# Reordering the hand-written step list of the attention phase in a two-layer decoder step

## The chip, the cores and the metric

The kernel runs as one program on the 8 cores of one Trainium2 chip. Each core has its own slice of the batch and the cores do not talk to each other. The metric is the device time of the slowest core in microseconds. Three executions were timed before the change: 1827.12, 1937.83 and 2057.27 us, median 1937.83. The execution that the profiler recorded took 1830.04 us; the span of its slowest core, core 0, is 1828.5 us, and the other cores lie between 1811.9 and 1825.0 us. Every time below is one of the profiled execution.

## The reference, cut to what matters

One step of a decoder with two layers. The attention half of a layer, on which all of the change works, and the norm that opens the other half:

```python
h = _rmsnorm(x, p['g_attn']) * (1 + sc_a) + sh_a
q, k, v, zu, zv = jnp.split(h @ p['w_in'], IN_SPLITS, axis=-1)
q = _rope(_rmsnorm(q...)); k = _rope(_rmsnorm(k...))
a_out = attend(q, k, v, p['sinks'])            # window of 128, softmax with sinks
u  = gelu(zu)
vg = _layernorm(gelu(zv), ln_g, ln_b)          # 4 groups of 128 channels
s_out = u * (causal w_s @ vg + b_s)            # the gating
x = x + g_a * (concat(a_out, s_out) @ p['w_out'])
h = _rmsnorm(x, p['g_ffn']) * (1 + sc_f) + sh_f
hu = h @ p['w_ffn_in']                         # then conv of width 3, SiLU gate, down projection
x = x + g_f * ((silu(gate) * up) @ p['w_ffn_out'])
```

Each core has 19 blocks of 128 prompt positions and one block of 128 sample rows (16 sequences of 8 positions).

## The kernel before, in words

x stays in on-chip memory, transposed (channels on partitions). A layer is an attention phase and an FFN phase, with a meeting of all engines between them.

**Tiles and blocks.** The 20 columns of 128 positions are blocks B0 to B19, two to a tile (T0 to T9); B19 is the sample block. Layer 0 works on B0 to B19, layer 1 on B1 to B19, where T9 holds B19 alone.

**The step list.** The function `layer_flow` (L105 on) writes the order of the attention phase down as one list of steps (kind, tile or block, argument). Each of the five engines walks the same list and emits its own part of a step, so moving a step moves its instructions on every engine that has some. There is no scheduler: an engine takes its instructions in this order, and each waits for semaphores. The steps with their engines:

- `sq`, `nrm`, `xr`, `h`: the norm of a tile's x. ScalarE squares (L749), TensorE sums with a matrix of ones, ScalarE takes the root (L755, L756), VectorE multiplies x by it (L987), ScalarE scales and shifts (L773). The tile worked on is two or three ahead.
- `zv`, `u`: gate projections on TensorE, gelu on ScalarE (L780, L785), which loads a function table (L780), and the exponential behind it loads the other one (L801).
- `lnst`, `lnr`, `xh`: layer norm of the gate values. VectorE gathers statistics (L1003, L1009), ScalarE takes the root (`lnr`, L794, L795), VectorE applies it in eight instructions a tile (`xh`, L1016), GpSimd multiplies by the gain (L1226).
- `qkv`, `ss`, `qn`, `rope`, `tqk`: projection of the block two ahead, its norm per head (VectorE L1031 and L1036, ScalarE L820 and L821), rotary on GpSimd (L1205 to L1213), transposition on TensorE (L543) and its copy by ScalarE (L827).
- `sc` 0 and 1: scores against the previous and the own block on TensorE (L557, L569), exponentials on ScalarE (L801). Both use the same PSUM pair, so the second `sc` of TensorE waits for the first exponential.
- `pv`, `on`, `to`: probabilities times values, the division by the denominator (VectorE L1022 to L1027), transposition and copy (ScalarE L837). In the sample block `pv` has two parts on TensorE: the product, and a transposition of what ScalarE copied out (L599).
- `z`: the gating matmul (L605, L613) and the product with u on VectorE (L1048), called the gate product below.
- `wo` 0 to 3 and `xadd` 0 to 3: the output projection of the tile before, a quarter a time on TensorE, and the addition to x on VectorE (L1058; L1063 and L1064 for sample rows).
- `mod` (layer 0 only): two chunks of the modulation vector, whose weights GpSimd loads two chunks ahead (L1171).

**The ring.** `nrm`, `fnrm`, `zv`, `u`, `tqk`, `wo` and `mod` share two PSUM banks in turn. `ring_free` makes each wait until the one two places before it in the list has been read out: for a `wo` that is its `xadd`, for a `tqk` ScalarE's copy, for a `mod` VectorE's addition.

**The end of the phase.** In the last two blocks the first norm of the FFN is made in two halves: `fsq` squares (ScalarE L714), `fnrm` sums and takes the root (L722, L723), `fx` 0 to 3 and `fh` 0 to 3 (and 4 to 7 for the second half) multiply on VectorE (L919) and scale and shift on ScalarE (L731). `fclose` saves the last columns for the FFN passes. `fw` makes GpSimd issue the loads of the first four chunks of `w_ffn_in` (L1144). In the list before, all eight `fx`/`fh` of a half stand together at the end of their block:

```python
if ending >= 0:
    steps += [(k, first, 4 * ending + j) for j in range(4) for k in ("fx", "fh")]
```

Of the kernel before, what the change touches and what calls it, by code (L numbers as in the profile page):

```python
# [93 lines left out]
def layer_flow(l):  # L94
    cols = list(range(l, 20))
    tiles = [Tile(l, i, cols[2 * i:2 * i + 2]) for i in range(10)]
    blks = [B for T in tiles for B in T.blks]
    mods = [Chunks(i) for i in range(16)] if l == 0 else []
# [10 lines left out]
    first = ffn_passes(l)[0]  # L109
# [3 lines left out]
    steps = gelus(tiles[0]) if l == 1 else front[0] + gelus(tiles[0]) + front[1]  # L113
# [6 lines left out]
    for i, B in enumerate(blks):  # L120
        T, attn = B.T, not B.kv_only
        opens, last = B is T.blks[0], B is T.blks[-1]
        ending = i - len(blks) + 2
        before, after, after2, after3 = (tile(T.idx + k) for k in (-1, 1, 2, 3))
        proj = blks[i + 2] if i + 2 < len(blks) else None
        pairs = [] if before is None else ([0, 1, 2, 3] if len(T.blks) == 1 else [2 * B.b, 2 * B.b + 1])
# [2 lines left out]
        if opens:  # L129
# [3 lines left out]
            if after:  # L133
                steps += [("lnst", after.full[0], 0)]
            steps += xs[4:5] + gl[3:4] + xs[6:7]
        if ending == 0:
            steps += [("fw", first, 0)]
        if ending >= 0:
            steps += [("fsq", first, ending)]
        steps += [("sc", B, 0)] if attn else []  # L140
        steps += [("wo", before, p) for p in h1]
        steps += [("sc", B, 1)] if attn else []
        steps += xs[5:6]
        steps += [("xadd", before, p) for p in h1]
        steps += [("qkv", proj, 0)] if proj else []
        if last and after3:
            steps += [("sq", after3, 0)]

        for C in mods[2 * i - 2:2 * i] if 1 <= i < 3 else mods[i + 1:i + 2] if i >= 3 else []:
            steps += [("mod", C, 0)]  # L150
        steps += [("fnrm", first, ending)] if ending >= 0 else []
        steps += [("pv", B, 0)] if attn else []
        steps += xs[7:8]
        steps += [("tqk", blks[i + 1], 0)] if i + 1 < len(blks) else []
        steps += [("on", B, 0)] if attn else []
        steps += [("ss", proj, 0)] if proj else []
        steps += [("wo", before, p) for p in h2]
        steps += [("qn", proj, 0), ("rope", proj, 0)] if proj else []
        if opens and after:
            steps += [("lnst", X, 0) for X in after.full[1:]] + [("lnr", after, 0)]  # L160
        steps += [("to", B, 0)] if attn else []
        steps += [("xadd", before, p) for p in h2]
        if last and after3:
            steps += [("nrm", after3, 0)]
        if opens and after:
            steps += [("xh", X, 0) for X in after.full]
        steps += [("z", B, 0)] if attn else []
        if ending >= 0:
            steps += [(k, first, 4 * ending + j) for j in range(4) for k in ("fx", "fh")]
    steps += [("fclose", first, 0)]  # L170
    for p in range(4):
        steps += [("wo", tiles[-1], p), ("xadd", tiles[-1], p)]
    return tiles, blks, pre, steps


# [35 lines left out]
def build_nc(values):  # L211
# [10 lines left out]
    with st:  # L222
# [8 lines left out]
        idf = sb("idf", [128, 128])  # L231
# [195 lines left out]
        def _(e):  # L427
# [42 lines left out]
            def attention(l, steps):  # L470
                tiles, blks = plans[l][0:2]
                for kind, X, arg in steps:
# [98 lines left out]
                    elif kind == "pv":  # L571
# [13 lines left out]
                        else:  # L585
                            e.wait_ge(*VC_IN.at(l))
                            e.wait_ge(*POOL_ONES.at((l, "vc")))
                            for kv in range(2):
# [7 lines left out]
                            e.wait_ge(*ACT_OS.at(l))
                            for kv in range(2):
                                for h in range(4):
                                    ins = e.transpose(PV[:, kv, h * 65:h * 65 + 65], oS[0:65, kv, h * 128:h * 128 + 128], idf[0:65, 0:65])  # L599
                            ins.then_inc(*PE_OT.up(l))  # L600
# [900 lines left out]
```

## Time and profile before

| what | value |
|---|---|
| timed executions | 1827.12, 1937.83, 2057.27 us |
| profiled execution | 1830.04 us, its span 1828.5 us |
| TensorE (PE) busy | 1605.5 us, 88% |
| VectorE (DVE) busy | 1150.0 us, 63% |
| ScalarE (ACT) busy | 995.2 us, 54% |
| GpSimd (POOL) busy | 620.2 us, 34% |
| chain that ended last | PE 66%, ACT 9%, DMA 8%, DVE 7% |

The attention phase of layer 0 runs to about 407 us, that of layer 1 from about 985 to 1314 us; the FFN phases fill the rest. Busy time tells how much of the span an engine worked. The chain of waits goes back from the last instruction to whatever released each one; only time on it can shorten the run. "[x <-E]" behind an instruction is the time for which its engine sat idle before it and the engine whose event ended that.

### The profile page before, as it was taken

Reading aid. Unit: us, or ns where it says so; the run is one execution under the profiler, and the core shown is the slowest. Engines: PE = TensorE matmul, PEld = TensorE weight load, DVE = VectorE, ACT = ScalarE, POOL = GpSimd, SP = SyncE. Lnnn points to the kernel's source line nnn. Section 1 sums busy time; section 2 is a strip of 40 time slices with the busy share of each in tenths; the row PEclk is TensorE's granted clock in tenths of the full one; section 3 lists DMA queues with packets and bytes.
Section 4 is the critical chain, followed back from the end, with each engine's and each line's share of the span. In section 5 each row is a group of like instructions: output and inputs, shape, how many; then the busy total and the mean of one; then the engine's idle time right before and its main releaser. Section 6 shows DMA issues by size and latency. Waiting matters only on the chain.

```text
span 1828.5 us, 32801 instructions; the slowest of 8 cores (1811.9 to 1828.5 us)
## 1 busy us (share of the span) xinstructions
PE 1605.5 (88%) x11665; PEld 1006.7 (55%) x11724; DVE 1150.0 (63%) x2352; ACT 995.2 (54%) x1794; POOL 620.2 (34%) x823
## 2 busy tenths in 40 slices
PE   1378989869999999999996688898699999999998
PEld 1245666545555555555553355566466665656665
DVE  0246576648873789469821557576599459946972
ACT  1466666546662556347722566665566536735750
POOL 1134343515540455024410324344054224503430
PEclk9789999989999999999997799999899999999999
DMA  9963120239994699638486100000296658657745
GB/s 163 256 127 56 27 46 14 34 50 157 154 146 78 103 155 141 111 53 139 79 148 124 10 1 1 1 1 15 61 152 105 109 118 145 102 99 139 134 81 129
DMA packets 66054, 172.20 MB, mean 94 GB/s; under 512 B 14176, under 2 KB 21348, under 8 KB 64872
## 3 DMA queue, kind: packets, MB, share of 16 engines
q0 software_dynamic: 49312, 142.86, 48.7%
q1 hardware_dynamic: 16584, 27.24, 5.0%
q8 instruction: 99, 1.62, 0.3%
q14 instruction: 59, 0.48, 0.1%
HBM read 301.42 MB, written 11.49 MB: 171 GB/s over the span
## 4 chain that ended last, share of the span: by engine, by line
PE 66%; ACT 9%; DMA 8%; DVE 7%; issue 7%; SPq 1%; POOL 1%; ACTq 0%; DVEq 0%; POOLq 0%
PE ps_qkv L431 21%; PE ps_pv L684 16%; PE ps_scores L431 15%; PE ps_ring L431 10%; DMA sb_OV<-w_ffn_in 3%; DMA sb_OV<-w_ada 2%; ACT sb_OV L801 2%; DMA sb_OV<-lngb 2%; ACT sb_OV L731 1%; DVE sb_OV L1098 1%; ACT sb_OV L749 1%; PE ps_scores L557 1%; DVE sb_OV L1100 1%; DMA sb_OV<-w_ffn_out 1%; DVE sb_OV L1003 1%
## 5 line engine op out<-in xcount | busy, mean ns | idle before, releaser
L431 PE MATMUL ps_qkv<-sb_OV 128*128 128x370 bf16 (+4 forms) x2700 | 477.9, 331 | 26.4 <-DMA sb_OV<-w_ffn_in 9.5
L1256 POOL TENSOR_TENSOR sb_OV<-sb_OV 128x368 bf16<-128x368 f32 (+2 forms) x264 | 260.4, 987 | 497.1 <-ACT sb_OV L868 494.2
L431 PEld LDWEIGHTS ps_qkv<-sb_OV 128*128 128x128 bf16 x2720 | 263.0, 99 | 210.1 <-issue 51.8
L431 PE MATMUL ps_scores<-sb_OV 128*128 128x370 bf16 (+2 forms) x2112 | 363.6, 325 | 0.0
L684 PE MATMUL ps_pv<-sb_OV 128*128 128x368 bf16 (+2 forms) x2112 | 346.3, 326 | 12.2 <-DVE sb_XT L1076 6.2
L431 PE MATMUL ps_ring<-sb_OV 128*128 128x256 bf16 (+2 forms) x2214 | 284.1, 286 | 28.7 <-DVE sb_XT L1064 9.9
L863 ACT ACTIVATE sb_OV<-ps_qkv,sb_small 128x368 f32<-128x368 f32 (+2 forms) x264 | 175.5, 667 | 241.2 <-PE ps_qkv L431 240.6
L684 PEld LDWEIGHTS ps_pv<-sb_OV 128*128 128x128 bf16 x2112 | 207.5, 98 | 148.4 <-issue 18.4
L431 PEld LDWEIGHTS ps_scores<-sb_OV 128*128 128x128 bf16 x2112 | 206.3, 98 | 136.4 <-issue 1.9
L431 PEld LDWEIGHTS ps_ring<-sb_OV 128*128 128x128 bf16 x2216 | 204.6, 100 | 97.3 <-issue 46.7
L863 ACT ACTIVATE sb_OV<-ps_scores,sb_small 128x368 f32<-128x368 f32 (+2 forms) x264 | 175.7, 666 | 75.4 <-PE ps_scores L431 75.3
L1098 DVE SCALAR_TENSOR_TENSOR sb_OV<-ps_qkv,sb_small,sb_OV 128x368 f32<-128x368 f32 (+2 forms) x264 | 160.9, 609 | 42.1 <-ACT sb_OV L863 35.9
L1098 DVE SCALAR_TENSOR_TENSOR sb_OV<-ps_scores,sb_small,sb_OV 128x368 f32<-128x368 f32 (+2 forms) x264 | 161.4, 611 | 17.9 <-ACT sb_OV L863 12.0
L1100 DVE SCALAR_TENSOR_TENSOR sb_OV<-ps_scores,sb_small,sb_OV 128x368 f32<-128x368 f32 (+2 forms) x264 | 161.7, 613 | 9.3
L1076 DVE SCALAR_TENSOR_TENSOR sb_XT<-ps_pv,sb_MOD,sb_XT 128x368 f32<-128x368 f32 (+2 forms) x80 | 48.6, 611 | 189.2 <-PE ps_pv L684 189.2
L1100 DVE SCALAR_TENSOR_TENSOR sb_OV<-ps_qkv,sb_small,sb_OV 128x368 f32<-128x368 f32 (+2 forms) x264 | 161.7, 612 | 9.3
L1205 POOL TENSOR_TENSOR sb_OV<-sb_OV 128x640 f32<-128x640 f32 (+1 forms) x39 | 57.7, 1480 | 323.4 <-DVE sb_OV L1036 230.7
L868 ACT ACTIVATE sb_OV<-sb_OV 128x368 f32<-128x368 f32 (+2 forms) x264 | 134.0, 510 | 0.1
L1058 DVE SCALAR_TENSOR_TENSOR sb_XT<-ps_ring,sb_MOD,sb_XT 128x256 f32<-128x256 f32 (+1 forms) x152 | 62.7, 452 | 63.6 <-PE ps_ring L431 63.5
L801 ACT ACTIVATE sb_OV<-ps_scores 128x1024 bf16<-128x1024 f32 x74 | 75.6, 1021 | 43.9 <-PE ps_scores L569 43.8
L557 PE MATMUL ps_scores<-sb_msk,sb_idb 128*128 128x512 bf16 x148 | 45.7, 391 | 57.5 <-ACT sb_OV L801 57.5
L773 ACT ACTIVATE sb_OV<-sb_OV,sb_MOD 128x256 bf16<-128x256 f32 (+1 forms) x152 | 80.4, 585 | 24.9 <-DVE sb_OV L987 24.7
(125 smaller groups left out, 1480.0 us busy)
## 6 DMA issues: line engine op xcount, KB each, us to landing
sb_OV<-w_ffn_in POOLq DMA_DIRECT2D x132, 512.0 KB, 7.8
sb_OV<-w_ffn_out POOLq DMA_DIRECT2D x48, 704.0 KB, 9.0
sb_OV<-w_ada POOLq DMA_DIRECT2D x48, 256.0 KB, 6.8
sb_OV<-w_ada POOLq DMA_DIRECT2D x16, 512.0 KB, 5.4
sb_XT<-xT SPq DMA_DIRECT2D x3, 2048.0 KB, 20.9
yT<-sb_XT SPq DMA_DIRECT2D x2, 2944.0 KB, 14.9
sb_OV<-w_ada POOLq DMA_DIRECT2D x4, 1024.0 KB, 25.8
sb_XT<-xT SPq DMA_DIRECT2D x4, 1024.0 KB, 22.1
```

The lines of the kernel that those rows point to most:

```text
L431: ins = e.matmul(out, a, b, start=i == 0, stop=i == len(pairs) - 1)
L557: e.matmul(S[:, kv, :], idb[:], msk[:, B.mask, kb:kb + 1, :].to_broadcast([128, 4, 128]), start=True, stop=False)
L684: ins = e.matmul(PS[4 + u % 2][:, 0:B.OW], WD[n % NWD][:, f, :], actT[:, f, o:o + B.OW], start=f == 0, stop=f == NF - 1)
L773: ins = e.activation(hA[T.par][:, k, 0:T.pw], tmp[arg % 2][:, c, 0:T.pw], AF.Identity, bias=MOD[l][:, k, 0:1], scale=MOD[l][:, 8 + k, 0:1])
L801: e.activation(P[:, arg, :, :], S[:, :, :], AF.Exp, scale=0.125)._wait_ge(*PE_SC.at((B.n, arg))).then_inc(*ACT_P.up((B.n, arg)))
L863: e.activation(conv[half][v % NCV][:, 0:B.OW], ps[:, 2:B.N], AF.Identity, bias=conv_bT[:, l, j:j + 1], scale=conv_wT[:, l, 2, j:j + 1]).th ...
L868: e.activation(cg, cg, AF.Silu)._wait_ge(*DVE_CONV.at((A.n, w, 0, 0))).then_inc(*ACT_SILU.up((A.n, w)))
L1058: ins = e.scalar_tensor_tensor(xs, bank[:, o:o + T.pw - T.lo], MOD[l][:, 16 + m, 0:1], xs, ALU.mult, ALU.add)
L1098: e.scalar_tensor_tensor(dst, ps[:, 1:B.N - 1], conv_wT[:, l, 1, j:j + 1], dst, ALU.mult, ALU.add)._wait_ge(*ACT_CONV.at((A.n, v, half))). ...
L1100: e.scalar_tensor_tensor(dst, ps[:, 0:B.N - 2], conv_wT[:, l, 0, j:j + 1], dst, ALU.mult, ALU.add)._wait_ge(*DVE_CONV.at((A.n, v, half, 1) ...
L1205: e.tensor_tensor(qkn[:, c0:640], qkn[:, c0:640], gqk[:, c0:640], ALU.mult)._wait_ge(*DVE_QN.at(B.n)).then_inc(*POOL_ROPE.up((B.n, "g")))
L1256: e.tensor_tensor(actT[:, f, o:o + B.OW], conv[0][v % NCV][:, 0:B.OW], conv[1][v % NCV][:, 0:B.OW], ALU.mult)._wait_ge(*ACT_SILU.at((A.n, ...
```

## The change

Only positions in the step list change, and one step is split in two. No arithmetic and no buffer changes. In a block of the steady part:

- `lnr` and `xh` of the next tile leave the first block of a tile and stand behind `sc` 0 of the second block.
- the later `xadd` stands right behind its `wo`, ahead of `qn` and `rope`.
- `z` stands ahead of `nrm`; `sq` stands behind `tqk`.
- in layer 0, where a first block has one `mod`, it stands ahead of `sc` 1.

At the end, the work on the FFN's norm begins in B17 (`ending` now counts three blocks) and its `fx` and `fh` are spread over B17 to B19; the second part of the sample's `pv` becomes a step `ot`; `fclose` stands behind the second quarter of the last `wo`.

```diff
-        ending = i - len(blks) + 2
+        ending = i - len(blks) + 3
...
-        if ending == 0:
+        if ending == 1:
             steps += [("fw", first, 0)]
-        if ending >= 0:
-            steps += [("fsq", first, ending)]
+
+        chunks = [("mod", C, 0) for C in (mods[2 * i - 2:2 * i] if 1 <= i < 3 else mods[i + 1:i + 2] if i >= 3 else [])]
         steps += [("sc", B, 0)] if attn else []
+        if last and after:
+            steps += [("lnr", after, 0)] + [("xh", X, 0) for X in after.full]
         steps += [("wo", before, p) for p in h1]
+        if ending == 2:
+            steps += [("fh", first, 1), ("fx", first, 3)]
+        early = opens and len(chunks) == 1
+        steps += chunks if early else []
         steps += [("sc", B, 1)] if attn else []
         steps += xs[5:6]
         steps += [("xadd", before, p) for p in h1]
         steps += [("qkv", proj, 0)] if proj else []
-        if last and after3:
-            steps += [("sq", after3, 0)]
...
-        steps += [("fnrm", first, ending)] if ending >= 0 else []
+        steps += [] if early else chunks
+        if ending >= 1:
+            steps += [("fnrm", first, ending - 1)]
+        if ending == 2:
+            steps += [("fh", first, 2)]
         steps += [("pv", B, 0)] if attn else []
         steps += xs[7:8]
         steps += [("tqk", blks[i + 1], 0)] if i + 1 < len(blks) else []
+        if last and after3:
+            steps += [("sq", after3, 0)]
+        if ending == 0:
+            steps += [("fsq", first, 0)]
+        if ending == 2:
+            steps += [("wo", before, p) for p in h2] + [("xadd", before, p) for p in h2] + [("fx", first, 4), ("ot", B, 0), ("fh", first, 3)]
         steps += [("on", B, 0)] if attn else []
+        if ending == 1:
+            steps += [("fx", first, 0), ("fx", first, 1), ("fsq", first, 1)]
         steps += [("ss", proj, 0)] if proj else []
-        steps += [("wo", before, p) for p in h2]
+        if ending < 2:
+            steps += [("wo", before, p) for p in h2]
+            steps += [("xadd", before, p) for p in h2]
         steps += [("qn", proj, 0), ("rope", proj, 0)] if proj else []
         if opens and after:
-            steps += [("lnst", X, 0) for X in after.full[1:]] + [("lnr", after, 0)]
+            steps += [("lnst", X, 0) for X in after.full[1:]]
+        if ending == 2:
+            steps += [("fx", first, 5), ("fh", first, 4)]
         steps += [("to", B, 0)] if attn else []
-        steps += [("xadd", before, p) for p in h2]
+        if ending == 2:
+            steps += [("fx", first, 6)]
+        steps += [("z", B, 0)] if attn else []
+        if ending == 1:
+            steps += [("fh", first, 0), ("fx", first, 2)]
+        if ending == 2:
+            steps += [("fh", first, 5), ("fx", first, 7), ("fh", first, 6), ("fh", first, 7)]
         if last and after3:
             steps += [("nrm", after3, 0)]
-        if opens and after:
-            steps += [("xh", X, 0) for X in after.full]
-        steps += [("z", B, 0)] if attn else []
-        if ending >= 0:
-            steps += [(k, first, 4 * ending + j) for j in range(4) for k in ("fx", "fh")]
-    steps += [("fclose", first, 0)]
     for p in range(4):
         steps += [("wo", tiles[-1], p), ("xadd", tiles[-1], p)]
+        if p == 1:
+            steps += [("fclose", first, 0)]
```

In TensorE's part the second half of the sample's `pv` (the wait for ScalarE's copy, eight transpositions, the signal) now stands under `elif kind == "ot"`, word for word.

## Rows read from the trace of the kernel before

**Rows 1.** Stretches: length, busy us and count by engine, granted clock, DMA share, GB/s.
```profile
213.50:243.90 30.40, 27.53 (x257) 19.04 (x261) 20.04 (x55) 20.51 (x36) 12.65 (x17) 1.00 0.24 36
...
381.00:407.00 26.00, 17.83 (x142) 12.48 (x143) 11.36 (x31) 9.72 (x15) 0.00 (x0) 0.79 0.02 3
...
1107.00:1137.00 30.00, 26.84 (x225) 18.16 (x228) 19.20 (x50) 20.52 (x36) 11.14 (x15) 1.00 0.00 1
```

**Rows 2.** Timeline of TensorE, tile T3 of layer 1: start, us, instruction.
```profile
1117.38 0.59 PE L557 MATMUL ps_scores<-sb_msk,sb_idb 128*128 128x512 bf16 x2 [0.51 <-ACT sb_OV L801]
...
1128.08 0.59 PE L557 MATMUL ps_scores<-sb_msk,sb_idb 128*128 128x512 bf16 x2 [1.30 <-ACT sb_OV L801]
...
1128.92 2.77 PE L431 MATMUL ps_qkv<-sb_OV 128*128 128x512 bf16 x16
...
1132.55 1.91 PE L431 MATMUL ps_ring<-sb_OV 128*128 128x256 bf16 x16
...
1135.14 1.03 PE L431 MATMUL ps_ring<-sb_OV,sb_ones 128*128 128x256 bf16 x8 [0.47 <-ACT sb_OV L827]
...
1137.13 1.67 PE L431 MATMUL ps_ring<-sb_OV 128*128 128x512 bf16 x7 [0.51 <-DVE sb_XT L1058]
```

**Rows 3.** Timeline of ScalarE, the same tile.
```profile
1126.09 0.21 ACT L794 ACTIVATE sb_OV<-sb_OV 128x8 f32<-128x8 f32 x1 [2.15 <-DVE sb_OV L1009]
...
1126.92 1.02 ACT L801 ACTIVATE sb_OV<-ps_scores 128x1024 bf16<-128x1024 f32 x1
...
1132.49 1.91 ACT L749 ACTIVATE sb_OV<-sb_XT 128x2048 bf16<-128x2048 f32 x1
```

**Rows 4.** Timeline of VectorE, the same tile.
```profile
1123.97 0.82 DVE L1036 TENSOR_TENSOR sb_OV<-ps_qkv,sb_OV 128x640 f32<-128x640 f32 x1 [0.52 <-ACT sb_OV L821]
...
1125.97 0.84 DVE L1058 SCALAR_TENSOR_TENSOR sb_XT<-ps_ring,sb_MOD,sb_XT 128x256 f32<-128x256 f32 x2
1126.73 4.10 DVE L1016 TENSOR_SCALAR sb_OV<-sb_OV 128x128 f32<-128x128 f32 x8
1130.75 0.68 DVE L1048 TENSOR_TENSOR sb_OV<-ps_pv,sb_OV 128x512 bf16<-128x512 f32 x1
1131.35 0.86 DVE L1058 SCALAR_TENSOR_TENSOR sb_XT<-ps_ring,sb_MOD,sb_XT 128x256 f32<-128x256 f32 x2
```

**Rows 5.** Timeline of TensorE, first tiles of layer 0.
```profile
110.50 1.01 PE L557 MATMUL ps_scores<-sb_msk,sb_idb 128*128 128x512 bf16 x2 [4.89 <-ACT sb_OV L801]
...
142.42 0.70 PE L557 MATMUL ps_scores<-sb_msk,sb_idb 128*128 128x512 bf16 x2 [2.61 <-ACT sb_OV L801]
...
143.59 4.04 PE L431 MATMUL ps_qkv<-sb_OV 128*128 128x512 bf16 x16
```

**Rows 6.** Timeline of TensorE, ends of both attention phases.
```profile
382.18 1.01 PE L557 MATMUL ps_scores<-sb_msk,sb_idb 128*128 128x512 bf16 x2 [8.17 <-ACT sb_OV L801]
...
400.81 5.97 PE L431 MATMUL ps_ring<-sb_OV 128*128 128x256 bf16 x32 [4.35 <-DVE sb_XT L1064]
407.72 2.48 PE L431 MATMUL ps_qkv<-sb_OV 128*128 128x392 bf16 x14 [0.94 <-issue]
...
1288.12 1.01 PE L557 MATMUL ps_scores<-sb_msk,sb_idb 128*128 128x512 bf16 x2 [5.49 <-ACT sb_OV L801]
...
1310.49 3.38 PE L431 MATMUL ps_ring<-sb_OV 128*128 128x128 bf16 x32 [5.52 <-DVE sb_XT L1064]
1314.76 2.51 PE L431 MATMUL ps_qkv<-sb_OV 128*128 128x370 bf16 x15 [0.88 <-issue]
```

**Rows 7.** Timeline of ScalarE, end of layer 0.
```profile
373.42 5.02 ACT L731 ACTIVATE sb_OV<-sb_OV,sb_MOD 128x392 bf16<-128x392 f32 x8 [1.99 <-DVE sb_OV L919]
378.35 2.79 ACT L714 ACTIVATE sb_OV<-sb_XT 128x3120 bf16<-128x3120 f32 x1
```

**Rows 8.** Timeline of GpSimd, end of layer 0.
```profile
366.23 2.21 POOL L1144 DMA_DIRECT2D sb_OV<-w_ffn_in  x4
```

**Rows 9.** Issues by DMA: name, queue, count, KB each, median us to landing.
```profile
sb_OV<-w_ffn_in POOLq DMA_DIRECT2D x132, 512.0 KB, 7.8
```

More of the change, by code:

```diff
@@ L145, in layer_flow @@
         steps += [("qkv", proj, 0)] if proj else []
-        if last and after3:
-            steps += [("sq", after3, 0)]
-        for C in mods[2 * i - 2:2 * i] if 1 <= i < 3 else mods[i + 1:i + 2] if i >= 3 else []:
-            steps += [("mod", C, 0)]
-        steps += [("fnrm", first, ending)] if ending >= 0 else []
+        steps += [] if early else chunks
[3 more added lines that the diff above has]
+            steps += [("fh", first, 2)]
         steps += [("pv", B, 0)] if attn else []
@@ L594, in attention @@
                             ins.then_inc(*PE_PV.up(B.n))
[L596 to L600, printed above, removed]
+                    elif kind == "ot":
+                        e.wait_ge(*ACT_OS.at(l))
+                        for kv in range(2):
+                            for h in range(4):
+                                ins = e.transpose(PV[:, kv, h * 65:h * 65 + 65], oS[0:65, kv, h * 128:h * 128 + 128], idf[0:65, 0:65])
+                        ins.then_inc(*PE_OT.up(l))
                     elif kind == "to":
```

## The prediction

> **What bounds the kernel now.** I read the busy shares and the chain of waits first: TensorE is busy for 88% of the span and holds two thirds of the chain, so only TensorE's idle time is to be had. The stretches come next: a steady tile of layer 0 takes 30.4 us with TensorE busy for 27.5, one of layer 1 30.0 with 26.8, at a granted clock of 1.00, while the last 26 us before the FFN of layer 0 have 17.8 busy at a clock of 0.79 [rows 1]. So the attention phases leak some 3 us a tile, and their ends more. The timelines say at what. In a tile TensorE stops for the first exponential in the second block (1.30), in the first block (0.51), at the sum of squares (0.47) and at the next gate projection, which waits for an addition to x (0.51) [rows 2]. The longest one is ScalarE's doing: it sat idle for 2.15 us in `lnr`, waiting for VectorE's statistics, and the exponential stood behind it in the queue [rows 3].
>
> The profiled execution took 1830.0 us, 0.2% above the fastest of the three timed ones and 5.6% below their median; these three spread by 12.6%, more than anything argued here, so the forecast is for an execution like the fastest and like the profiled one. A measurement of this kernel tells about 2%, 37 us, from no change.
>
> **The steady tile, taken in layer 1 by the clock of rows 2 to 4.** `lnr` and `xh` issue the same two and eight instructions as before, later. (1) Without `lnr` ahead of it the exponential starts when its scores are there, near 1125.0 instead of 1126.92 [rows 3], and is over before the quarter of `wo` ends; the second `sc` starts about 1.4 earlier. (2) On VectorE the addition (0.84) moves ahead of `qn`, into the 0.52 of idle time there [rows 4]. It waits for its `wo` some 0.1, so `qn` and all behind it come 0.4 later, but the 0.84 behind the statistics is gone: the gate product starts near 1126.4, `xh` near 1127.05, when `lnr` has answered, and ends at 1131.1 (4.02 between starts); the addition behind it ends at 1131.95, against 1132.2 before [rows 4]. (3) That addition is now what comes late. The third `wo` of the block has its bank behind it in the ring. TensorE would be ready at 1131.0 and gets the bank at 1132.0, where before it passed at 1132.55 without a wait [rows 2]. So of the 1.4 only 0.5 are left there; the new wait is about 1.1. (4) `sq` (1.91) [rows 3] is behind the copy that `tqk` feeds, so the 0.47 at the sum of squares goes, as `z` stands ahead of it too, and the squares end at 1133.8, 0.7 ahead of need. (5) The fourth addition stands ahead of `qn` and ends about 1135.0, so the 0.51 goes. The next gate projection starts at 1135.5 instead of 1137.13: 1.6 us a tile. ScalarE's table load then ends 0.4 after the projection and is caught up within the gelus. In layer 0 the sum is nearly the same: the `mod` in the first block fills the 0.51 in front of `sc` 1 with about 0.4 of work, `tqk` in the second block waits for the addition in place of `wo`, and the sum is 1.45. GpSimd keeps the order of its steps but for `fw`, which passes one `xh` in layer 1; the loads of the `mod` weights are issued by the same `mod` as before and have two blocks to land. SyncE's stores keep their order. I put 0 on both.
>
> Five such tiles in each layer: 5 x 1.45 + 5 x 1.6 = 15.3. T7 of each layer, without `sq` and `nrm`, gains by (1) to (3) alone, 0.9 and 0.7, together 1.6. T8 stands with the ends, below.
>
> A rule of the Trainium skill speaks for more. Its page Perfetto Trace Analysis, section Optimizing Tensor Performance, wants independent groups to rotate through PSUM banks, so that the read-out of one overlaps the matmuls of the next; by it the ring would hide the addition, and the tile would gain 2.7 instead of 1.6. The rows show a ring of two whose read-outs stand in VectorE's queue, and give 1.6.
>
> **The first tiles.** In T0 the second `sc` waits 4.89 for an exponential that stands behind the same `lnr` [rows 5]; 2.5 of them go. VectorE's `xh` ends as late as before and now holds the division of `on`, so at the next tile 2.2 are left in layer 0 and 3.0 in layer 1. In T1 the wait of 2.61 goes, and with it the low clock behind it: the projection took 4.04 there [rows 5], against 2.77 at full clock [rows 2]. I get 2.8 and 3.9. Together 11.9.
>
> **The ends.** Layer 0: the exponential of B19 started near 381.1, behind eight `fh` (5.02) and the square of the second half (2.79) [rows 7]. Now the square stands in B18 ahead of `to`, and six of the eight `fh` stand behind the exponential: 2.79 + 3.77 = 6.56, with 0.85 that T8 gains by (1) to (3) 7.4, so the second `sc` of B19 starts at 374.8 instead of 382.18 [rows 6]. From there to the first up projection it took 25.5. The 4.35 that the third `wo` waited behind eight `fx`/`fh` and `fclose` go but for 0.5; the low clock, in all 0.79 over this stretch [rows 1], goes with the idle time ahead of it (the 32 matmuls of the last two `wo` took 5.97 where 16 take 1.91, 2.1 too much; the first two of the scores 1.01 against 0.59, and I put 0.5 on the sum behind them) [rows 2, 6]. New are waits of about 1.6 in B19: `to` waits for `on`, which waits in VectorE's queue behind `fx` 4 and the addition. 25.5 - 3.85 - 3.0 + 1.6 gives 20.2, and following the queues step by step 19.9: the FFN starts at 394.7, 13.0 earlier. Layer 1: the same with 5.49 and 5.52 in place of 8.17 and 4.35 [rows 6]. Its square of the first half now stands ahead of B19's head norm on ScalarE, so `rope` and the transposition of B19 gain nothing; the second `sc` comes at 1282.8 (5.3 earlier) and the FFN at 1302.6, 12.1 earlier. The first four chunks of `w_ffn_in` are issued at 366.2 as before [rows 8], 512 KB each, 7.8 us to landing [rows 9]; at 394.7 the FFN still starts over 20 us after the last issue. The passes themselves are not touched.
>
> **The sum:** 15.3 + 1.6 + 11.9 + 13.0 + 12.1 = 53.9. From it I take 3: the waits of 1.6 to 2.3 in each end come close to the 2.61 behind which the clock fell [rows 5], and a fall costs about 1.3 each time by the 4.04 against 2.77. 1830 - 51 = 1779.
>
> Unknown costs, both ends. The new wait at the bank: the addition may be hidden (0) or come a full `xh` late (4.1) [rows 4]; I take 1.1, from the queue's own durations. The spread norm: the ladder of `fx` and `fh` can pass unseen, or show in full once more, another 5.0 an end [rows 7]; I take 1.6, as six of the eight lie beside TensorE's work.
>
> **The rivals.**
> *A, the ends pay half.* In B19 VectorE and ScalarE alternate in fourteen steps, and each `fx` waits for the `fh` two before. For it: an addition or `on` behind an `fx` that waits is late for TensorE. Against: VectorE was busy for only 11.4 of the last 26 us [rows 1]. If each end gives back 6: 1779 + 12 = 1791.
> *B, the queue of VectorE eats the tile.* The wait moves from the exponential to the bank, and the tile gains nothing: 1779 + 18 = 1797, with A 1809. For it: the addition behind `xh` ends only 0.25 earlier than before. Against: the two waits at the end of the tile go by their own moves.
> *C, slower.* `xh` in the second block of each tile, with the addition behind it. The gap at the ring grows past the 2.61 at which the clock went to its lower level, 1.2 GHz [rows 5]. Each tile then pays the slip and about 1.7 for the projections behind it at half speed. With 16 tiles, a slip of 1.5 takes back what the tiles gave and costs 16 x 1.7 = 27, which eats up the ends; that is the point from which it decides. A slip of 3 costs 16 x (3.0 - 1.5 + 1.7) = 51 against 25 of the ends: 1856. Against: nothing in VectorE's queue is waited for between statistics and addition but `lnr`, and ScalarE reaches that early.
> *D, no effect.* The order changes and the idle time only moves: 1830. The steps do have instructions on the engines named, and the rows give the waits, so little for it.
>
> **How the numbers follow.** My forecast 0.55, A 0.15, B (with or without A) 0.17, C 0.06, D 0.07. Predicted 1779. The range: below, the bank wait hidden in ten tiles (11) and half of the deduction back, 1765; above, A and B together, 1809, and the first part of C and D left out. Faster by over 2% means under 1793: the forecast's case but for its upper edge, and half of A and a little of B: 0.66. Within 2%: 0.26. Slower: 0.08, C and a part of D.
>
> **What would show it.** In the changed profile: the idle time of TensorE before `sc` 1 of a second block gone; a wait of about 1 us on an addition (L1058) before the third `wo` (layer 1) or the transposition (layer 0); 28.4 and 28.95 us a tile; no 8.17 and 5.49 before `sc` 1 of B19; the clock at 1.00 up to the FFN, which begins 12 us earlier behind each attention phase's own gain; the same count of table loads. It would be wrong if a steady tile still took 30 us, if the third `wo` waited over 2.5, or if the FFN stretches grew.

## The result, and the profile after

The changed kernel takes 1775.98 us in the median (1773.9 to 1778.05). Against the kernel before the ratio is 0.973, with an interval of 0.970 to 0.975. Of the executions of the kernel before, two of the four here ran some cores at a lower granted clock and are left out, while five mild cases (1837 to 1840 us) among the thirteen beside parts 1 and 2 below are not, so that the ratios there are up to 0.005 too low (without the five: 0.987, 0.993, 0.989 and 0.997). In the experiments below the same kernel came to 0.972 (0.971 to 0.974) on another chip. The forecast was 1779, from 1830 for the profiled execution; the profiled execution of the changed kernel took 1773.9.

The page of the changed kernel: span, busy time by engine, and the chain of waits.

```profile
span 1772.4 us, 32860 instructions; the slowest of 8 cores (1761.7 to 1772.4 us)
...
PE 1598.1 (90%) x11724; PEld 1007.2 (57%) x11724; DVE 1158.1 (65%) x2352; ACT 995.9 (56%) x1794; POOL 625.7 (35%) x823
...
PE 69%; DVE 11%; DMA 8%; issue 4%; ACT 4%; SPq 1%; POOL 1%; DVEq 0%; ACTq 0%; POOLq 0%
```

The span of the slowest core fell by 56.1 us, that of the mean core by 52.7 (1820.3 to 1767.6); the rest is which core happens to be the slowest. The work did not fall: what went was time in which TensorE stood still or ran slowly. Where it went is read from the starts of the exponentials in the timelines of all eight cores, since each stretch has a fixed number of them. Mean over the cores, in us, for the kernels before and after and for three experiments told below:

| stretch | before | after | tiles only | end only | best mix |
|---|---|---|---|---|---|
| layer 0, start to T1 | 128.6 | 125.5 | 126.0 | 127.9 | 126.6 |
| T1 | 32.0 | 29.2 | 29.2 | 32.0 | 27.6 |
| T2 to T6, each | 30.43 | 29.07 | 29.08 | 30.43 | 27.89 |
| T7 | 28.2 | 27.5 | 27.5 | 28.2 | 26.1 |
| T8 to the FFN | 65.7 | 54.2 | 65.5 | 58.9 | 51.2 |
| layer 1, start to T1 | 64.0 | 61.5 | 62.4 | 65.2 | 62.0 |
| T1 | 31.4 | 26.9 | 26.9 | 31.4 | 26.4 |
| T2 to T6, each | 29.88 | 28.27 | 28.27 | 29.88 | 27.27 |
| T7 | 24.5 | 23.9 | 23.9 | 24.5 | 22.9 |
| T8 to the FFN | 54.4 | 44.2 | 53.7 | 46.0 | 42.5 |

In the column "end only" the stretches of layer 0 are the mean of six cores; cores 6 and 7 took 34.7 us for T1 and 31.2 for each of T2 to T6, although the order of steps there is that of before. The attention of layer 0 gave 25.1 us and that of layer 1 25.9, together 51.0; the two FFN stretches (576.5 and 513.5 before) gave 0.6 and 1.2 more, which is within their spread over the cores. The first rows, which hold the loading at the start, differ by a microsecond or two from run to run.

Three stretches of the changed kernel on core 1: a steady tile of each layer, and the last 22.5 us before the FFN of layer 0 (columns as in [rows 1], whose rows they answer).

```profile
1086.60:1114.99 28.39, 26.69 (x234) 18.34 (x230) 19.97 (x49) 20.80 (x36) 11.62 (x14) 1.00 0.01 2
193.90:223.00 29.10, 27.61 (x263) 19.28 (x261) 20.94 (x55) 20.63 (x36) 13.10 (x17) 1.00 0.23 38
360.50:383.00 22.50, 17.33 (x144) 12.32 (x145) 13.71 (x38) 11.96 (x19) 0.00 (x0) 0.85 0.35 57
```

TensorE's busy time in a tile is as before, the tile is shorter. In the end it is busy for 17.3 us where it was for 17.8, at a granted clock of 0.85 in place of 0.79. The timelines of core 1 in the tile of layer 1, TensorE, ScalarE and VectorE in turn (they answer [rows 2 to 4]):

```profile
1089.27 0.59 PE L578 MATMUL ps_scores<-sb_msk,sb_idb 128*128 128x512 bf16 x2
...
1094.85 1.91 PE L452 MATMUL ps_ring<-sb_OV 128*128 128x256 bf16 x16 [1.19 <-DVE sb_XT L1080]
...
1097.26 1.04 PE L452 MATMUL ps_ring<-sb_OV,sb_ones 128*128 128x256 bf16 x8
...
1108.36 0.59 PE L578 MATMUL ps_scores<-sb_msk,sb_idb 128*128 128x512 bf16 x2 [0.51 <-ACT sb_OV L823]
...
1089.17 0.21 ACT L816 ACTIVATE sb_OV<-sb_OV 128x8 f32<-128x8 f32 x1 [0.53 <-DVE sb_OV L1031]
1090.23 1.02 ACT L823 ACTIVATE sb_OV<-ps_scores 128x1024 bf16<-128x1024 f32 x1 [0.61 <-PE ps_scores L590]
...
1089.73 4.19 DVE L1038 TENSOR_SCALAR sb_OV<-sb_OV 128x128 f32<-128x128 f32 x8
1093.84 0.87 DVE L1080 SCALAR_TENSOR_TENSOR sb_XT<-ps_ring,sb_MOD,sb_XT 128x256 f32<-128x256 f32 x2
```

The second block's `sc` 1 (1089.27) no longer waits, nor does the sum of squares (1097.26). The `wo` at 1094.85 waits 1.19 us for an addition to x that starts behind `xh` (4.19) on VectorE. The end of layer 0 on TensorE, core 1:

```profile
360.53 0.59 PE L578 MATMUL ps_scores<-sb_msk,sb_idb 128*128 128x512 bf16 x2 [1.10 <-ACT sb_OV L823]
...
363.83 0.68 PE L614 MATMUL ps_pv<-sb_OV 128*65 128x32 bf16 x16
...
369.31 0.38 PE L627 MATMUL ps_pv<-sb_idb,sb_OV 128*128 128x128 bf16 x4 [2.40 <-DVE sb_OV L1049]
...
371.77 8.19 PE L452 MATMUL ps_ring<-sb_OV 128*128 128x256 bf16 x48 [1.63 <-DVE sb_OV L1070]
380.13 1.91 PE L452 MATMUL ps_ring<-sb_OV 128*128 128x256 bf16 x16 [0.17 <-DVE sb_XT L1086]
382.98 1.32 PE L452 MATMUL ps_qkv<-sb_OV 128*128 128x392 bf16 x7 [0.94 <-issue]
```

Of the 8.17 before `sc` 1 of B19 [rows 6; 8.19 on core 1] 1.10 is left; `to` waits 2.40 for `on`, `wo` 1.63 for the gate product, and then 48 matmuls take 8.19 us. At a granted clock of 1.00 16 take 1.91 and 32 take 3.65, so 48 would take 5.4 (an estimate from these two).

### The profile page after: what moved, and what is told of

The parts are those of the page before. It is cut to its first block, busy times and chain, and to the rows that moved or that the text cites. A ratio compares the mean times of both kernels' runs of the same rounds, so it can differ in the third digit from the quotient of the medians.

```text
span 1772.4 us, 32860 instructions; the slowest of 8 cores (1761.7 to 1772.4 us)
## 1 busy us (share of the span) xinstructions
PE 1598.1 (90%) x11724; PEld 1007.2 (57%) x11724; DVE 1158.1 (65%) x2352; ACT 995.9 (56%) x1794; POOL 625.7 (35%) x823
## 4 chain that ended last, share of the span: by engine, by line
PE 69%; DVE 11%; DMA 8%; issue 4%; ACT 4%; SPq 1%; POOL 1%; DVEq 0%; ACTq 0%; POOLq 0%
PE ps_qkv L452 20%; PE ps_pv L706 17%; PE ps_scores L452 16%; PE ps_ring L452 14%; DVE sb_OV L1038 3%; DMA sb_OV<-w_ffn_in 3%; DMA sb_OV<-w_ada 2%; DMA sb_OV<-lngb 2%; DVE sb_OV L1120 1%; DVE sb_XT L1080 1%; DVE sb_OV L1122 1%; DMA sb_OV<-w_ffn_out 1%; ACT sb_OV L771 1%; PE ps_scores L578 1%; DVE sb_OV L941 1%
## 5 line engine op out<-in xcount | busy, mean ns | idle before, releaser
L452 PEld LDWEIGHTS ps_qkv<-sb_OV 128*128 128x128 bf16 x2720 | 262.1, 99 | 202.2 <-issue 42.5
L452 PE MATMUL ps_ring<-sb_OV 128*128 128x256 bf16 (+2 forms) x2216 | 285.1, 287 | 26.1 <-DVE sb_XT L1080 11.2
L452 PEld LDWEIGHTS ps_ring<-sb_OV 128*128 128x128 bf16 x2216 | 205.8, 100 | 95.1 <-issue 44.2
L1120 DVE SCALAR_TENSOR_TENSOR sb_OV<-ps_scores,sb_small,sb_OV 128x368 f32<-128x368 f32 (+2 forms) x264 | 161.5, 612 | 17.0 <-ACT sb_OV L885 11.1
L1080 DVE SCALAR_TENSOR_TENSOR sb_XT<-ps_ring,sb_MOD,sb_XT 128x256 f32<-128x256 f32 (+1 forms) x152 | 63.4, 456 | 53.7 <-PE ps_ring L452 53.5
L1260 POOL DMA_DIRECT2D sb_OV<-w_ffn_out x48 | 25.7, 536 | 190.4 <-PE ps_pv L706 188.6
```

The costliest lines, as they stand in the source:

```text
L452: ins = e.matmul(out, a, b, start=i == 0, stop=i == len(pairs) - 1)
L1080: ins = e.scalar_tensor_tensor(xs, bank[:, o:o + T.pw - T.lo], MOD[l][:, 16 + m, 0:1], xs, ALU.mult, ALU.add)
L1120: e.scalar_tensor_tensor(dst, ps[:, 1:B.N - 1], conv_wT[:, l, 1, j:j + 1], dst, ALU.mult, ALU.add)._wait_ge(*ACT_CONV.at((A.n, v, half))). ...
```

## Experiments

Each is a full kernel that computes everything. The edits are to the step list; a line with - or + stands for the steps removed or added.

**1. The two halves by themselves.** Theory: the tiles and the ends are worth about as much each and add up. Rival: the ends pay only half, or each needs the other. The first kernel is the changed one with the old ending:

```diff
-  ending = i - len(blks) + 3      # fsq, fx, fh spread over B17 to B19
+  ending = i - len(blks) + 2      # all eight fx/fh of a half behind their block, fclose ahead of wo(T9,0)
```

> The changed order of the attention tiles (lnr and xh behind the first exponential of the last block, xadd ahead of qn, sq behind tqk, nrm behind z, the odd mod early), with the old ending (fsq, fx, fh and fclose where they were). Theory 'two parts that add up': by the step marks of the changed profile the tiles gave 2.5 + 4.3 + 8.3 in layer 1 and 0.9 + 2.8 + 6.7 in layer 0 and some 2 for T7 and T8 of the two, together 27 to 30 us of the 50; ratio to before 0.984 to 0.986. Steady tiles 29.1 and 28.3 us, the 26 us from sc 1 of B19 to the FFN unchanged. Rival 'the ends paid less than they seem and part of their gain is the tiles' (an earlier exponential in T8 brings the ends forward)': 36 or more us, ratio under 0.981.

The ratio was 0.983 (0.978 to 0.988). All its stretches up to T7 are those of the changed kernel, and the ends are those of before to 0.7 us (the table). By the table the tiles' order gives 28.5 us up to the FFN of layer 1, the theory's 27 to 30; the ratio alone would not tell it from the rival's. The wait in B19 is back, on core 1:

```profile
368.37 1.01 PE L560 MATMUL ps_scores<-sb_msk,sb_idb 128*128 128x512 bf16 x2 [8.16 <-ACT sb_OV L805]
...
388.34 5.06 PE L434 MATMUL ps_ring<-sb_OV 128*128 128x256 bf16 x32 [4.31 <-DVE sb_XT L1068]
```

The second is the kernel before with the new ending:

```diff
+  spread fsq, fx, fh over B17 to B19; ot a step; fclose between wo(T9,1) and wo(T9,2)
   lnr, xh, xadd, sq, nrm, mod of all other blocks as before
```

> The old order of the tiles with the new ending alone (norm of the FFN over B17 to B19, ot as a step, fclose between the last wo). Theory 'add up': the two ends give 22 to 25 us, ratio 0.986 to 0.988; the waits for on (2.4) and for the gate (1.6) of the changed kernel stand here too. Rival: 12 us or less, ratio over 0.993, because without the tiles' moves the exponential of B19 stands behind lnr and the additions again.

The ratio was 0.988 (0.983 to 0.993), but the ends gave 6.8 and 8.3 us (table), not 22 to 25: neither the theory nor the rival (12 or less) had the size, and that the ratio is the theory's is luck. With the ends' share of the tiles' order (0.2 and 0.7) that makes 7.0 and 9.0, where both together give 11.6 and 10.2. The missing part in layer 0 is in T8 and B18, on core 1:

```profile
350.91 0.59 PE L580 MATMUL ps_scores<-sb_msk,sb_idb 128*128 128x512 bf16 x2 [1.50 <-ACT sb_OV L825]
...
362.14 3.57 PE L454 MATMUL ps_ring<-sb_OV 128*128 128x256 bf16 x16 [3.32 <-DVE sb_OV L1072]
```

With the old order VectorE adds to x only behind `to`, and makes the gate product of B17 behind that; `wo` waits 3.32 us and then runs 16 matmuls in 3.57 instead of 1.91. In the changed kernel that `sc` 1 does not wait; the `wo` behind it waits 1.44 for its bank and the one in B18 1.35 for the gate product, and each takes 1.91. So 2.0 us of waits (4.8 against 2.8) and 1.7 of clock, 3.7 of the missing 4.6, are what the ending takes from the new order of T8; the rest was not traced.

**2. Which part of the tile's order does it.** Theory: with `lnr` and `xh` moved alone VectorE takes most of the gain back at the bank; the rest is worth 0.6. Rival: the parts are independent. Both kernels have the old ending.

```diff
 sc(B,0)                      # last block of a tile
+lnr(after) xh(after)         # were in the first block, ahead of to and z
 wo(before) sc(B,1) xadd(before)
```

> Of the change only lnr and xh behind the first exponential of the last block; xadd, sq, nrm, mod and the ending as before. Theory 'VectorE takes it back': the 1.30 before sc 1 goes, but the addition (0.86) stands behind xh (4.1) and the third wo (layer 1) or tqk (layer 0) waits 1 us or more for its bank; a steady tile gains 0.4 to 0.7, first tiles 9 to 12 in all; together 15 us, ratio 0.992. Rival 'the exponential was the only bound': 1.3 a tile, 25 us with the first tiles, ratio 0.986. Third way: the gap at the bank grows past 2.6, the clock falls and the kernel is no faster.

The ratio was 0.986 (0.981 to 0.991), the rival's number. A tile of layer 1 gave 1.14 us in the mean, one of layer 0 0.93, between the theory's 0.4 to 0.7 and the rival's 1.3; T1 gave 2.8 and 3.2. The same tile of layer 1, TensorE of core 1:

```profile
1109.97 1.91 PE L434 MATMUL ps_ring<-sb_OV 128*128 128x256 bf16 x16 [1.00 <-DVE sb_XT L1062]
...
1113.86 7.11 PE L434 MATMUL ps_ring<-sb_OV 128*128 128x512 bf16 x48 [0.45 <-DVE sb_XT L1062]
```

The wait at the bank is there, at 1.00, as the theory said. But it stands ahead of the sum of squares, whose 0.47 [rows 2] is gone with it: a wait earlier in the tile hides a later one. The theory counted 1.3 less 1.0 and forgot that. The listed waits then make some 0.85; the other 0.3 is between the projection and `pv`, whose starts lie 2.61 us apart here and 2.87 in the kernel before. There the gate product, which reads the banks of `pv`, ends only at 1131.43 [rows 4]; that this held `pv` is likely, and not tried.

```diff
-lnr, xh behind sc(B,0)       # back in the first block
 xadd ahead of qn; sq behind tqk; nrm behind z; the odd mod ahead of sc(B,1)
```

> The complement of the run before: lnr and xh stay in the first block, but xadd of the second half stands ahead of qn, sq behind tqk, nrm behind z, and the odd mod in front of sc 1; old ending. Theory: the 0.47 and 0.51 at the end of the tile go, the statistics come 0.4 later and the wait for the second block's exponential grows from 1.3 to about 1.7; 0.6 a tile, first tiles nothing: 6 us, ratio 0.997. Rival 'parts are independent': 1.0 a tile, 10 to 12 us, ratio 0.994.

The ratio was 0.994 (0.991 to 0.996); a tile gave 0.54 in layer 1, near the theory's 0.6, and 0.44 in layer 0, about half of the rival's 1.0. The theory put nothing on the first tiles, but T1 gave 1.5 in layer 0 and 0.9 in layer 1, so that the total is nearer to the rival's; why T1 gave that was not looked into. On core 1:

```profile
1120.08 0.59 PE L559 MATMUL ps_scores<-sb_msk,sb_idb 128*128 128x512 bf16 x2 [1.73 <-ACT sb_OV L804]
...
1127.29 1.05 PE L433 MATMUL ps_ring<-sb_OV,sb_ones 128*128 128x256 bf16 x8 [0.19 <-ACT sb_OV L752]
```

The exponential's wait grew from 1.30 [rows 2] to 1.73, as the early addition delays the statistics by 0.4. The two parts of a tile add up to the whole within 0.1 us: 1.14 + 0.54 against 1.61.

**3. The wait at the bank.** Theory: the 1.19 is the length of `xh` in VectorE's queue and goes if half of `xh` stands behind the addition. Rival: the wait moves on to `to`.

```diff
 lnr(after)
-xh(B) xh(B+1)
+xh(B)
 wo(before) sc(B,1) xadd(before)
+xh(B+1)
```

> The changed kernel, with the second block's xh moved behind the first addition to x (four of the eight xh instructions, 2.1 us, ahead of the addition instead of eight). Theory 'the 1.19 at the bank is VectorE's queue and nothing else': the addition ends at least 1.2 us earlier, the wait for it goes, but on now stands behind the second half of xh and to waits some 0.6 for it; a steady tile gains 0.6 to 0.8 us (28.3 to 27.6 in layer 1), 8 tiles a layer 10 to 12 us, ratio to before 0.967. Rival 'an order on VectorE only moves the wait' (to waits the whole 1.2): no gain, ratio 0.973. The first of two in which the wait at the bank is taken apart.

The ratio was 0.965 (0.964 to 0.967). The tile fell to 27.27 in layer 1, by 1.0 where the theory had 0.6 to 0.8, and to 28.18 in layer 0. In layer 1 no listed wait but the 0.51 of the first block is left; the third `wo` is the first line below. In layer 0, where the `mod` shares the ring, it waits 0.36 for the `mod`'s bank, and `to` waits 0.54 for `on`, as the theory had it (core 1):

```profile
1084.59 1.91 PE L454 MATMUL ps_ring<-sb_OV 128*128 128x256 bf16 x16
...
197.28 1.91 PE L454 MATMUL ps_ring<-sb_OV 128*128 128x256 bf16 x16 [0.36 <-DVE sb_MOD L978]
199.73 0.38 PE L629 MATMUL ps_pv<-sb_idb,sb_OV 128*128 128x128 bf16 x4 [0.54 <-DVE sb_OV L1051]
```

The half behind `on` instead:

```diff
-xadd(before) xh(B+1) ... pv tqk sq on ss
+xadd(before)         ... pv tqk sq on xh(B+1) ss
```

> As the run before, but the second half of xh stands behind on, ahead of ss. Theory: the 1.19 at the bank goes and to is not late; the sum of squares may wait 0.2 to 0.4 for sq (1.9 behind the copy of tqk); rs, to's copy and the root come some 1 us later on ScalarE, inside its slack. A steady tile gains 1.0 to 1.2, in all 16 to 19 us, ratio 0.964. Rival 'ScalarE becomes late' (rs waits for ss, and the copies and the root behind it): the gelus or the next first exponential wait 1 us more, no gain against the run before, ratio 0.967 or above.

The ratio was 0.966 (0.962 to 0.969): 27.89 in layer 0, a gain of 1.2 as the theory said, and 27.52 in layer 1, only 0.75. Each place is the better one in one layer. In both kernels the split also made B18 of layer 0 longer by 1.0 to 1.4 us and T8 shorter by 0.5, so it costs where the gate product is late anyway; the two ratios can't be told apart.

**4. The ends.** Theory: the waits for `on` and the gate are `fx` and `xadd` ahead of them on VectorE. Rival: the ladder of `fh` on ScalarE sets the FFN's start.

```diff
-xadd(T8) fx4 ot fh3 on fx5 fh4 to fx6 z fh5 fx7 fh6 fh7
+fx4 ot fh3 on xadd(T8) to z fx5 fh4 fx6 fh5 fx7 fh6 fh7
```

> The changed kernel with another order in B19 alone: fx 4 ahead of on, the additions behind on, and fx 5 and 6 behind the gate product. Theory 'the waits for on (2.4) and for the gate (1.6) are fx and xadd ahead of them in VectorE's queue': they shrink to about 0.7 and 0.3, 2.5 to 3 us an end, and if the last wo keep their clock of 2.4 GHz up to 2.5 more; 5 to 10 us in all, ratio 0.969. Rival 'ScalarE's ladder of fh decides the FFN's start': fx 5 to 7 come later, the FFN waits for fh 7, and nothing is gained.

The ratio, 0.973 (0.971 to 0.976), can't be told from that of the changed kernel. The end of layer 0 did become 2.8 us shorter (18.35 from the second exponential of B19 to the FFN, against 21.10), that of layer 1 not at all (19.13 against 19.17). Core 0, then core 1, of this kernel:

```profile
366.68 0.38 PE L625 MATMUL ps_pv<-sb_idb,sb_OV 128*128 128x128 bf16 x4 [1.38 <-DVE sb_OV L1047]
368.50 3.65 PE L450 MATMUL ps_ring<-sb_OV 128*128 128x256 bf16 x32 [0.98 <-DVE sb_OV L1068]
373.32 3.65 PE L450 MATMUL ps_ring<-sb_OV 128*128 128x256 bf16 x32 [1.17 <-DVE sb_XT L1084]
...
372.20 5.12 PE L450 MATMUL ps_ring<-sb_OV 128*128 128x256 bf16 x32 [0.98 <-DVE sb_OV L1068]
377.48 3.66 PE L450 MATMUL ps_ring<-sb_OV 128*128 128x256 bf16 x32 [0.16 <-DVE sb_XT L1084]
```

In layer 0 `on` and the gate came earlier (2.40 to 1.38, 1.63 to 0.98), so those steps were a part of the waits; the theory wanted 0.7 and 0.3, and 5 to 10 us in all. In layer 1 the additions, now behind `fx` 5 and 6, made `wo` wait 0.92 and 0.39, which ate it. The rival, an FFN that waits for the last `fh`, does not show.

```diff
-on(B18) fx0 fx1 fsq1 wo(T7,3) xadd to z fh0 fx2 | sc(B19,0) wo fh1 fx3 sc(B19,1) xadd
+on(B18) fsq1 wo(T7,3) xadd to z fx0 fx1 | sc(B19,0) fh0 fx2 wo fh1 sc(B19,1) xadd fx3
```

> As the run before, and in B18 the gate product ahead of fx 0 and 1, fh 0 behind the first exponential of B19 and fx 3 behind the addition. Theory: the wait of wo for the gate in layer 1 (1.96) goes, and with it the low clock behind it that three of eight cores showed (32 matmuls in 5.32 instead of 3.65); layer 1 gains 2 to 3.5 more than the run before, layer 0 nothing (its wait of 1.35 is on B17's product): ratio 0.967. Rival: fx comes 2 us later and root 1 waits for fx 3, so that wo or ot waits there, no gain.

The ratio was 0.969 (0.967 to 0.971). In layer 1 `wo` waits 0.80 instead of 1.96, no core ran slowly behind it (in the changed kernel two did, not three), and from the first exponential of B18 to the FFN it took 33.2, against 35.2 in the run before and 34.6 in the changed kernel: the theory's place, and the low end of its 2 to 3.5. The last `wo` of layer 1 now wait 2.43 for an addition and run slowly behind it, on core 1:

```profile
1235.01 3.65 PE L454 MATMUL ps_ring<-sb_OV 128*128 128x256 bf16 x32 [0.80 <-ACT sb_OV L861]
...
1254.51 3.31 PE L454 MATMUL ps_ring<-sb_OV 128*128 128x128 bf16 x32 [2.43 <-DVE sb_XT L1088]
```

In layer 0 B18 became 1.2 shorter and the next step 1.2 longer. The stretches of both ends give 3.8 us against the changed kernel, the ratios some 6 with an uncertainty of about 5.

**5. What beats both kernels.** The gains put together:

```diff
+layer 0: xh(B+1) behind on, layer 1: behind xadd, both up to T7; B19 as in the first of part 4
+layer 1: B18 as in the second of part 4
```

> The changed kernel with what the four runs before showed as gain: the second half of xh behind on in layer 0 and behind the addition in layer 1 (as long as there is a tile after the next; in T8 the split had made the wait for the gate product longer), B19 as in the kernel with the additions behind on, and in layer 1 B18 as in the one with the gate product ahead of fx 0. Theory 'the parts add up': 8 tiles of 1.2 and 1.0 us, 2.8 of the end of layer 0, 1.4 of that of layer 1, 21 to 23 us under the changed kernel, ratio to before 0.960. Rival 'a gain of the ends hides behind the clock': the tiles' 17 alone, 0.963.

The ratio was 0.961 (0.960 to 0.963), 1759.4 us against 1779.5 of the changed kernel on the same chip: 20.1 us, where the theory had 21 to 23 and the rival the tiles' 17 alone. By the table 15.3 are the tiles', 3.0 the end of layer 0, 1.6 that of layer 1. A second mix:

```diff
-xadd(T8,2) xadd(T8,3) to z fx5 fh4 fx6 fh5 fx7 fh6 fh7 wo(T9,0) xadd(T9,0)
+xadd(T8,2) to z xadd(T8,3) fx5 fh4 fh5 wo(T9,0) xadd(T9,0) fx6 fx7 fh6 fh7
```

> As the run before, and in the end of both layers the second addition of T8 behind the gate product (layer 1) and fx 6 and 7 behind the first addition of T9. Theory: the waits of 0.92 and 0.39 for additions behind fx 5 and 6 and 0.5 of the 1.40 for the gate go, 1.5 us in layer 1, 0 to 0.5 in layer 0; against the run before 0.999. Rival: fh 7 now comes last and the FFN waits for it, up to 2 us slower than the run before.

1759.5 us, no difference (ratio 0.964, 0.960 to 0.968). The diff is that of layer 1; in layer 0 only `fx` 6 and 7 and `fh` 6 and 7 move. The equal times hide two changes: the end of layer 1 got 1.1 shorter, where 1.5 was expected, and that of layer 0 1.1 longer, where on six cores `wo` waits 1.42 for an addition behind `fx` 6 and 7, and three cores ran `wo` slowly instead of two. The run beside them:

> The changed kernel as it is, on the same chip as the two runs before it, so that they can be compared with it and not only with the kernel before: ratio to before 0.973 as measured at first; steady tiles 29.07 and 28.3 us.

0.972 (0.971 to 0.974), and 29.07 and 28.27 us a tile.

**6. The square on ScalarE.** Theory: `fsq` 0 holds B19's head norm, the gate product and `rope`. Rival: it only moves.

```diff
-tqk(B18) fsq0 on ss wo xadd qn rope to z
+tqk(B18) on ss wo xadd qn rope to fsq0 z
```

> The best mix so far (its end of layer 1 as in the second mix), and in both layers fsq 0, the square of the FFN norm's first half (2.8 us on ScalarE), moved from B17's copy of tqk behind the copy that follows to. Theory 'fsq 0 stands ahead of B19's head norm on ScalarE, and so holds qn, the gate product behind it and rope': qn of B19 comes some 2.5 us earlier, the wait of wo(T8,0) for the gate in layer 0 (1.35) and of tqk for rope in layer 1 (0.91) go, and the second exponential's wait in B18 grows by 0.4: 0.9 and 0.8 us, ratio to before 0.960. Rival 'the square only moves': it stands now ahead of the first exponential of B18, sc 1 waits 2 us or more, and the kernel is 2 us slower than the mix, 0.963.

0.9615 (0.960 to 0.963), the mix's ratio, which lies between the two forecasts; the timelines have to tell. The rest of this kernel is the best mix with the end of layer 1 of the second one. TensorE of core 1, layer 0 and then layer 1:

```profile
335.94 1.91 PE L461 MATMUL ps_ring<-sb_OV 128*128 128x256 bf16 x16 [1.34 <-DVE sb_OV L1079]
...
1195.65 0.59 PE L587 MATMUL ps_scores<-sb_msk,sb_idb 128*128 128x512 bf16 x2 [1.26 <-ACT sb_OV L832]
1198.78 0.44 PE L573 MATMUL ps_ring<-sb_idb,sb_OV 128*128 128x128 bf16 x5 [0.36 <-DVE sb_XT L1089]
```

In layer 0 the wait for the gate stayed, so the square was not its cause; what is, was not found. In layer 1 the wait of `tqk` fell from 0.91 to 0.36 and that of `sc` 1 rose from 0.17 to 1.26: the rival, with 1.3 for its 2.

## Why the prediction was right or wrong

The step of the prediction that failed is the term for the clock in its sum of the ends: 3.0 us were to come back at each, and on core 1 in layer 0 it was some 1.1, as the slow matmuls moved behind the new waits. The total came close all the same, since the 3 us taken off it for such falls of the clock are about what the ends lack.

**The steady tile.** 1.61 us in layer 1 and 1.36 in layer 0 against 1.6 and 1.45; the new wait at the bank 1.19 and 1.18 against 1.1. The sum was right and its division was not: by part 2 of the experiments `lnr` and `xh` bring 1.1, not 0.5, and the end of the tile 0.54, not 0.98, as the early addition takes 0.4 back at the exponential and the bank's wait hides the sum of squares. The prediction took (1) to (3) and (4) and (5) as separate; each changes what the other is worth.

**The rule that was weighed.** It gave 2.7 for a tile. The changed kernel gave 1.6. With half of `xh` behind the addition the tile gives 2.6 in layer 1 (29.88 to 27.27), and in the best mix 2.5 in layer 0. The Trainium skill's page Perfetto Trace Analysis, section Optimizing Tensor Performance, has matmul groups rotate through banks so that read-outs overlap them; the rows agree once the read-out does not stand behind the whole of `xh`. With the order that was written the bank waited 1.19.

**T7 and the first tiles.** T7: 0.8 and 0.7 against 0.9 and 0.7. T0 and T1 of layer 1: 7.0 against 6.9 (2.5 and 4.4 to 3.0 and 3.9). In layer 0 T1 gave 2.8, as forecast; T0 3.1 by the mean, against 2.2, a difference within the spread of the start.

**The ends.** 11.6 and 10.2 against 13.0 and 12.1: these terms were missed. In layer 0 the second `sc` of B19 came 8.5 earlier where 7.4 was forecast, and from there on 3.1 were gained, not 5.6. The end of layer 0 before, TensorE of core 1:

```profile
380.10 1.01 PE L557 MATMUL ps_scores<-sb_msk,sb_idb 128*128 128x512 bf16 x2 [8.19 <-ACT sb_OV L801]
...
385.89 0.68 PE L593 MATMUL ps_pv<-sb_OV 128*65 128x32 bf16 x16
387.77 0.69 PE L599 MATMUL ps_pv<-sb_idf,sb_OV 65*128 65x65 f32 x8 [1.20 <-ACT sb_OV L830]
...
392.04 3.65 PE L431 MATMUL ps_ring<-sb_OV 128*128 128x256 bf16 x32 [1.17 <-DVE sb_OV L1048]
400.06 5.03 PE L431 MATMUL ps_ring<-sb_OV 128*128 128x256 bf16 x32 [4.37 <-DVE sb_XT L1064]
```

On core 1 the waits behaved as in the sum: of the 4.37 ahead of the third `wo` 0.17 are left, and `to` and the gate wait 4.03 together (2.40 + 1.63), where before ScalarE's copy and the gate were waited for 1.20 and 1.17: 1.7 more, against a forecast 1.6. The step that failed is the one on the clock. 3.0 us were to come back with the idle time ahead of the slow matmuls; but behind the 2.40 for `on` and 1.43 to 1.63 for the gate seven cores ran 48 matmuls in 7.7 to 8.2 us, and the eighth 32 in 5.07. Slow matmuls cost core 1 3.9 us before (6.5 in place of 4.0 from `sc` 1 to the end of `pv`, and 5.03 in place of 3.65 for the last 32) and 2.8 after, so some 1.1 came back. In layer 1 `sc` 1 of B19 came 4.6 earlier and not 5.3, and the timeline shows where: `fx` 0 and 1 took 3.5 us (last section), the gate came late, `wo` waited 1.96 and two cores fell to the lower clock behind it; the rest, 5.6 for 6.8, has again waits of 2.50 and 1.51 and slow last `wo`. The forecast had put such falls at 3 us, as a deduction from the total: 53.9 less 3 is 50.9, and the attention phases gave 51.0. So the falls were foreseen, and then priced twice in opposite ways: as 6.0 regained in the ends and as 3 lost from the total. That the total held is in part luck: the ends lack 3.3, the first tiles gave 0.9 more than forecast and the steady tiles 0.4 less. Two of the prediction's own figures do not follow from its terms: 1779 less 11 and 1.5 is 1766.5 and not 1765, and B's tiles are 15.3 + 1.6, 16.9 and not 18.

**The rivals.** A, half an end, did not come for the change as a whole (11.6 and 10.2), though its mechanism is there, as `to` waits 2.40 for an `on` that stands behind `fx` 4 and an addition; the new ending alone gave 6.8 and 8.3. B has its mechanism (the wait moved to the bank, 1.19 for 1.30), and not its price, since the tile still gained. C did not come: the gap at the bank stayed at 1.2, and the granted clock in the tiles at 1.00. Nor did D.

**The other signs.** No 8.17 or 5.49 is left, tiles take 28.3 and 29.1, the FFN stretches did not grow, and the table loads are 53 in both. Wrong was "the clock at 1.00 up to the FFN".

## What to carry to other kernels

Where in-order queues feed each other, list the waits of a period in order and ask of each one removed both what was hidden behind it and what the edit delays; waits do not add. A long step made of equal instructions can be split around the short one for which another engine waits: here that was worth 1.0 of a tile's 28.3 us, and cost 1.0 to 1.4 in the one block (B18 of layer 0) where VectorE was late already. Judge a change of order stretch by stretch, as a total can hide 1.1 us gained and 1.1 lost.

## What the runs showed of the hardware

**VectorE beside GpSimd.** `fx` multiplies two operands in on-chip memory. VectorE, then GpSimd, of core 1 in layer 1 of the changed kernel:

```profile
1230.74 0.92 DVE L941 TENSOR_TENSOR sb_OV<-sb_XT,sb_OV 128x740 f32<-128x740 f32 x1
...
1231.57 2.68 DVE L941 TENSOR_TENSOR sb_OV<-sb_XT,sb_OV 128x740 f32<-128x740 f32 x1
...
1235.63 1.87 DVE L941 TENSOR_TENSOR sb_OV<-sb_XT,sb_OV 128x740 f32<-128x740 f32 x1
1237.71 0.93 DVE L941 TENSOR_TENSOR sb_OV<-sb_XT,sb_OV 128x740 f32<-128x740 f32 x1 [0.21 <-ACT sb_OV L753]
...
1229.95 2.20 POOL L1166 DMA_DIRECT2D sb_OV<-w_ffn_in  x4
1232.13 1.32 POOL L1248 TENSOR_TENSOR sb_OV<-sb_OV 128x512 bf16<-128x512 f32 x1
1233.53 1.84 POOL L1250 TENSOR_TENSOR sb_OV<-sb_OV 128x512 f32<-128x512 f32 x1
1235.45 1.27 POOL L1251 TENSOR_TENSOR sb_OV<-sb_OV 128x512 f32<-128x512 f32 x1
```

The same instruction takes 0.92 while GpSimd only issues DMAs and 0.93 while it is idle, but 2.68 and 1.87 beside GpSimd's products, and one of those 1.84 where its like takes 1.27. In layer 0, where GpSimd had finished, each `fx` took 0.93 to 0.98. The second `fx` of layer 1 held the gate product by 1.8 us; no run took GpSimd's work away, so the cause is read, not tried. The Trainium skill, page SBUF — State Buffer, section Who interferes with whom, says that a VectorE instruction with two inputs in this memory contends with a GpSimd instruction that reads it; the rows agree.

**The clock and the same wait.** In the kernel with the additions behind `on` all cores show the same waits ahead of the last `wo` (1.38 and 0.98), and yet three ran the 32 matmuls behind them at 2.4 GHz throughout (3.65 us) and five did not (5.12 on core 1). Core 0 then waited 1.17 for a bank and core 1 only 0.16 (rows of part 4): from `to` to the FFN core 0 took 11.1 us and core 1 11.8. A fall that cost 1.5 in the matmuls cost 0.7 in time, as the rest came out of the next wait. Which cores fall changes from kernel to kernel, with the same waits; why stays open.
